# The opening of a fused layer on eight cores: order of the first weight and x requests, and a split first projection group

### Which function is being tuned?

```python
h = rmsnorm(r, g_mix)
proj = h @ w_in                       # columns: u | B | C | h
u = proj[..., :POOL_WIDTH]            # 512 columns: 4 groups of 128
bg, cg, hv = jnp.split(proj[..., POOL_WIDTH:], 3, axis=-1)
y_pool = pool_mix(u, ...)             # trailing means over 2, 4, 8, 16 rows
y_conv = bg * causal_dwconv(cg * hv)
r = r + concat([y_pool, y_conv]) @ w_out
# then the gated ConvFFN, the per-layer input embedding and the last RMSNorm
```

### Which lines change?

Unit 0 is requested right at the start, and units 1 to 3 when the first piece of x is in. Block 1's x waits for unit 2 instead of unit 0, and its first piece of four slices becomes two pieces of two. TensorE takes four of the eight sums of squares, then slices 0 to 3 of group u(0, 0), then the other four sums, then slices 4 to 7.

```diff
-X_PIECE = {0: (0, 0, 1, 1, 2, 2, 3, 3), 1: (4, 4, 4, 4, 5, 5, 8, 8), 2: (6,) * 4 + (7,) * 4, 3: (11,) * 8, 4: (10,) * 8}
+X_PIECE = {0: (0, 0, 1, 1, 2, 2, 3, 3), 1: (4, 4, 12, 12, 5, 5, 8, 8), 2: (6,) * 4 + (7,) * 4, 3: (11,) * 8, 4: (10,) * 8}
...
-        x_landed = [sem("x_landed%d" % i) for i in range(12)]
+        x_landed = [sem("x_landed%d" % i) for i in range(13)]
...
             def u_weighed_stage():
 
                 us = [unit(0, 0)]
-                for g in range(4):
-                    if g:
-                        us.append(unit(0, g))
+                side_by_side([(("u", 0, 0), (0,), us[0])], 0, 8, g_at, weighed_ready,
+                             after={3: lambda: ones("mix", 0)})
+                for g in range(1, 4):
+                    us.append(unit(0, g))
                     group(("u", 0, g), (0,), us[g], 8, g_at, weighed_ready)
...
-            ones("mix", 0)
+            ones("mix", 0, 4)
...
             e.dma_start(out=VEC[:, :], in_=vec_d).then_inc(vec_landed, 16)
+            weights(1)
             w.wait_ge(x_landed[0], 16)
-            weights(4)
+            weights(3)
...
             for q in range(4):
                 x_in(0, q, 2 * q, 2 * q + 2)
-            w.wait_ge(w_landed[0], 16)
-            x_in(1, 4, 0, 4)
+            w.wait_ge(w_landed[2], 16)
+            x_in(1, 4, 0, 2)
+            x_in(1, 12, 2, 4)
             x_in(1, 5, 4, 6)
             x_in(1, 8, 6, 8)
             x_in(2, 6, 0, 4)
```

### What did one profiled run look like?

One profiled execution on the slowest core, in us unless ns is written; L12 is line 12 of the kernel. 1 busy time (PEld: TensorE's weight loads), 2 busy tenths in 40 slices (PEclk: granted clock), 3 DMA queues, 4 the chain that ended last, 5 costly groups with the idle time before them and its releaser, 6 DMA issues.

```text
span 810.5 us, 12724 instructions; the slowest of 8 cores (808.2 to 810.5 us)
## 1 busy us (share of the span) xinstructions
PE 785.5 (97%) x4110; PEld 767.1 (95%) x4110; DVE 566.6 (70%) x841; ACT 355.3 (44%) x587; POOL 353.0 (44%) x442
## 2 busy tenths in 40 slices
PE   5999999999999999999999999999999999999994
PEld 3989999999999999999999999999999999999993
DVE  4688866977645775577654787885797786677466
ACT  3623344654204552454537555225552242355564
POOL 3641135344312445245448674237255154255552
PEclk9999999999999999999999999999999999999997
DMA  9862535073453225233355219684377946656524
GB/s 257 268 190 81 154 91 178 32 207 104 156 189 105 78 78 201 86 131 104 105 158 166 85 54 295 198 257 147 103 234 218 340 136 185 205 163 219 175 78 169
DMA packets 36063, 129.29 MB, mean 160 GB/s; under 512 B 4224, under 2 KB 6912, under 8 KB 35232
## 3 DMA queue, kind: packets, MB, share of 16 engines
q0 software_dynamic: 30928, 107.38, 42.8%
q1 hardware_dynamic: 5072, 21.10, 8.0%
HBM read 119.44 MB, written 9.88 MB: 160 GB/s over the span
## 4 chain that ended last, share of the span: by engine, by line
PE 88%; DVE 5%; DMA 3%; issue 1%; ACT 1%; POOL 1%; DVEq 0%; ACTq 0%; POOLq 0%; SPq 0%
PE PS L630 71%; PE PS L616 13%; PE PS L659 2%; PE PS L805 2%; DMA R<-xT 2%; DVE SCR L1238 1%; DMA WS<-wst 1%; DVE GB L1252 1%; ACT SCR L978 1%; DVE H L1119 0%; DVE R L1119 0%; DVE SCR L1231 0%; DVE SCR L1147 0%; POOL GB L1440 0%; POOL H L1489 0%
## 5 line engine op out<-in xcount | busy, mean ns | idle before, releaser
L630 PE MATMUL PS<-H,WS 128*128 128x418 f32 (+3 forms) x2560 | 495.0, 351 | 1.6 <-DVE GB L1252 1.3
L630 PEld LDWEIGHTS PS<-H,WS 128*128 128x128 f32 x2560 | 477.7, 188 | 9.3 <-issue 3.6
L1293 DVE SCALAR_TENSOR_TENSOR SCR<-PS,VEC,SCR 128x832 f32<-128x832 f32 (+3 forms) x288 | 247.2, 872 | 74.2 <-ACT SCR L1008 58.3
L1513 POOL TENSOR_TENSOR GB<-SCR 128x832 fp32r<-128x832 f32 (+3 forms) x72 | 112.3, 1560 | 200.9 <-DVE SCR L1293 125.5
L1008 ACT ACTIVATE SCR<-PS,VEC 128x832 f32<-128x832 f32 (+3 forms) x144 | 125.0, 875 | 115.4 <-PE PS L630 115.1
L1427 POOL DMA_DIRECT2D WS<-wst x204 | 111.9, 552 | 135.6 <-PE PS L630 95.9
L630 PE MATMUL PS<-GB,WS 128*128 128x416 f32 (+1 forms) x744 | 145.6, 352 | 1.5 <-DMA WS<-wst 1.4
L630 PEld LDWEIGHTS PS<-GB,WS 128*128 128x128 f32 x744 | 139.6, 189 | 4.0 <-issue 3.1
L616 PE MATMUL PS<-GB,WS 128*128 128x416 f32 (+1 forms) x552 | 107.6, 350 | 1.0 <-DVE GB L1180 1.0
L616 PEld LDWEIGHTS PS<-GB,WS 128*128 128x128 f32 x552 | 102.7, 188 | 2.6 <-issue 1.9
L1119 DVE SCALAR_TENSOR_TENSOR H<-R,VEC,PS 128x416 fp32r<-128x416 f32 (+1 forms) x104 | 61.4, 638 | 37.7 <-ACT PS L901 32.8
(11 more groups left out here) (88 smaller groups left out, 417.9 us busy)
## 6 DMA issues: line engine op xcount, KB each, us to landing
WS<-wst POOLq DMA_DIRECT2D x188, 512.0 KB, 5.5
yT<-R SPq DMA_DIRECT2D x4, 1664.0 KB, 8.7
WS<-wst POOLq DMA_DIRECT2D x16, 384.0 KB, 3.8
R<-xT SPq DMA_DIRECT2D x2, 1664.0 KB, 10.8
R<-xT SPq DMA_DIRECT2D x6, 416.0 KB, 7.6
R<-xT SPq DMA_DIRECT2D x3, 832.0 KB, 12.6
GB<-pT POOLq DMA_DIRECT2D x5, 416.0 KB, 3.7
SCR<-xT SPq DMA_DIRECT2D x1, 1664.0 KB, 13.3
```

What stands on the lines that cost most here:

```text
L630: ins = e.matmul(PS[:, homes.bank[name] + bi, 0:BN[c] + halo], lhs[:, k, :], rhs(c, k), start=k == 0, stop=k == nk - 1)
L1293: e.scalar_tensor_tensor(out=scr(A, S), in0=psv(bk, S, 2 - d, n + 2 - d), scalar=vcol(FW + 44 * (2 - d) + c), in1=scr(A, S), op0=ALU.mult, ...
L1513: e.tensor_tensor(out=g_wide(S, j - PARTS[pi][0]), in0=scr(A, S), in1=scr(V, S), op=ALU.mult).then_inc(pool_done, POOL.tick("g", j, S))
```

### What were the times without the change?

| what | value |
|---|---|
| time, median of 3 runs | 810.97 us (810.94 to 812.6) |
| profiled execution: time, span of its slowest core | 812.03 us, 810.5 us |
| spans of the eight cores | 808.2 to 810.5 us |
| TensorE busy | 785.5 us, 97% |
| VectorE / ScalarE / GpSimd busy | 70% / 44% / 44% |
| TensorE's share of the chain that ended last | 88% |
| mean granted TensorE clock, each core | 0.994 or 0.995 of 2.4 GHz |

### Did it help?

About level: a run takes 0.2% more time than it did.

The changed kernel took 813.04 us (median of 19 runs) against 811.13 us for the kernel before on the same chips. The ratio of the two is 1.002 with a 95% interval of 1.0013 to 1.0027: slower by 1.6 us, give or take 0.6. The forecast was 807.5 us.

The account below looks back on a forecast made before the run. TensorE, 97% busy, was taken to set the time, so a shorter opening counts in full: block 1 starting at 19.4 instead of 22.9 us saves 3.5, 811.0 - 3.5 = 807.5 us, range 805.8 to 809.8.

Parts of the forecast that it names:

- runs nearly without a gap: TensorE from block 1's start: stream stays dense, so the change is worth whatever it takes off the opening, 3.5 us.
- the first weight unit, asked for 3 us earlier, comes earlier: Opening: unit 0 requested about 3 us earlier, half of its group fits between the squares' sums; units land around 13.5 to 15.5 us.
- block 0's norm comes half a microsecond later: VectorE's eight applies of block 0 (4.55 us) come about half a microsecond later, leaving it free at 18.9 us.
- the forecast 19.4: TensorE's start of block 1, at 19.4 us instead of 22.9, once VectorE is free at 18.9: 3.5 us saved.
- a microsecond at block 1's start is a microsecond of the time: Block 1's start on TensorE: the 3.5 us saved there come off the whole time, 811.0 to 807.5 us.
- x of block 1 is requested near 14 us and x of block 2 is in by 27: DMA: block 1's first 0.4 MB lands near 17 to 18 us; x of blocks 1 and 2 by 27, TensorE needing it at 28.
- the other side: Block 1's first x piece lands at 22 us, block 2's later x starves TensorE for 2 us: 812.5 us; slower 0.04.
- the rows of the slowest core stand for all: Opening: VectorE's 3.95 us idle for block 1's x and TensorE's start at 22.90 us were taken as the basis.

Follow-up runs that it names:

- the split alone: Kernel before with only TensorE's order changed: four sums of squares, half of group u(0, 0), the other four sums, the other half; 811.20 us, ratio 1.000 (0.999 to 1.0009).

### Why was the prediction wrong?

The main cause of the measured loss is the wait in front of block 1's x. Put behind the third weight unit instead of the first, the request goes out near 16 us instead of 12.5, and block 2's x is in 3.2 us later (30.7 against 27.5 us, median over cores). With only that wait put back, everything else changed, the kernel took 810.6 and 811.4 us beside 811.4 for the kernel before and 813.0 for the changed one; with the early unit alone it took 811.5 us and with the split alone 811.2, against 811.3 for the kernel before beside them.

- **That TensorE "runs nearly without a gap" behind block 1's start, so that whatever the opening saves is saved in the end.** This step failed. Before the change a second path already held block 2's applies 1.4 us behind what TensorE's start allowed, so an earlier start alone should have gained little, though no run tested that. The path is this: GpSimd waits for block 2's x in its queue, then scales block 1's rows; VectorE needs the first of them for the pooling sums that stand between its applies (the multiplications by the norm) of blocks 1 and 2. In the changed kernel GpSimd's four row products ended at 42.7 us instead of 38.5 and ran beside VectorE's four pooling operations nearly to their end. These took 4.6 us (median over cores), where they took 4.0 before and 2.6 in the changed kernel with x requested as before. Block 2's applies began 2.1 us later, 0.2 to 0.3 us behind GpSimd's last product on every core, and over all runs a core's span grew by 0.9 us for a microsecond at that point. With two GpSimd adds taken out of that queue and x as late as ever, they began 1.5 us earlier and the time was 811.2 us (one execution); the kernel before gained too without these adds (809.9 us), for it has some of the same overlap.
- **That the first weight unit, asked for 3 us earlier, comes earlier.** It landed at 12.64 instead of 12.41 us. The DMA was already busy with block 0's x, and moved 246 GB/s between 5 and 10 us where it had moved 260. What the early unit took, block 0's last x lost: with the early unit alone it landed 2.5 us later. The DMA between 10 and 12 us on the slowest core (queue, packets, MB, share of 16 engines), first changed, then before:

```profile
q0 software_dynamic: 102, 0.36, 57.7%
q1 hardware_dynamic: 76, 0.22, 47.2%
```

```profile
q0 software_dynamic: 163, 0.61, 109.9%
q1 hardware_dynamic: 1, 0.00, 0.0%
```

  In the changed kernel both queues share these 2 us, where before x (q1) was done and weights (q0) had them alone. The Trainium skill, "DMA: Bandwidth & Descriptors", section on queues, rings and completion order, says that each DMA engine serves the queues that have work in turn, packet by packet; the traces agree in that 0.36 and 0.22 MB went side by side.
- **That block 0's norm comes half a microsecond later.** It came 3.5 us later (17.4 against 13.9). With the early unit alone it was 2.1 us, by the late x; with the split alone 3.4 us, since the last four sums of squares now stand behind a group that waits for weights until 12.8. The term was mis-sized by 3 us, and these are most of the 3.5 us by which block 1 started later than the forecast 19.4 (22.9; the median before was 21.4).
- **That a microsecond at block 1's start is a microsecond of the time.** It was not, so the late start does not explain the loss: with the split alone block 1 started 1.1 us later and the time was 811.2 us. Block 2's applies can begin some 18.2 us behind block 1's start on TensorE (18.1 with the split alone, 18.2 with all but the x request changed, 18.3 and 18.5 without the pair adds), and in the kernel before they began 19.6 us behind it, held by the overlap of GpSimd and VectorE. So 1.4 us of lateness were free there. Without the pair adds that hold is gone (18.3), and lateness is no longer free: there the changed kernel starts block 1 1.6 us later and is 1.6 us behind in core span.
- **That x of block 1 is requested near 14 us and x of block 2 is in by 27.** The request went out at 15.8 to 16.7, since the units landed later than the 13.5 to 15.5 us of the forecast. That was a slip in the sum: 3.9 MB at 260 to 338 GB/s from 3 us on gives 14.5 to 18 us. Between 16 and 18 us the DMA moved 0.13 to 0.29 MB by core instead of 0.58 to 0.72, and block 2's x was used at 30.7. Late landing of x was in the prediction only as the other side, and there as 2 us of TensorE's own wait; its 812.5 us came near the measured time, but the way by GpSimd was not seen. In the changed kernel TensorE waited for x behind block 1's start on two cores only (0.4 and 0.8 us).
- **That the rows of the slowest core stand for all.** They came from an odd core. The 3.95 us that VectorE idled for block 1's x, and the start at 22.90, were those of the slowest core. On the other seven the idle time was 1.4 to 2.3 us and the start 20.6 to 21.7. Even had all the rest held, 19.4 us would have saved 2 us, not 3.5.

What stays open: with the late request x also moved slower between 20 and 24 us (about 0.5 MB in 2 us on most cores looked at, with either size of piece, against 0.65 with the early request). No run tells why. Nor does one tell why VectorE's first pooling sum takes 1.2 us on some cores and up to 2.7 on others beside GpSimd's products.

### What carries over to other kernels?

An engine that waits for a transfer in its queue makes everything behind it wait too, also what has nothing to do with the transfer; before moving a transfer later, list what stands behind its waits on every engine. An earlier request brings data earlier only if the DMA has room at that time; here it took it from the input that the next step needed. Read an opening from all cores: the slowest core of a profile can be slow by a start that the others don't have.

### What did the runs show of the hardware?

VectorE and GpSimd hold each other up in elementwise products on SBUF. Beside GpSimd's products (1.08 us each when alone) VectorE's 128 x 832 operation took 1.72 us instead of 1.02, one of 128 x 15 took 1.05 instead of 0.17, and GpSimd's four products took 5.82 us instead of 4.22. The Trainium skill, "SBUF — State Buffer", section on the two separate sides, describes a port pair that a GpSimd operation or a VectorE operation with two SBUF inputs holds for its whole length while the other is blocked; the 128 x 15 operation, longer by 0.88 us, agrees with that and not with sharing by bandwidth.

Taking two GpSimd adds out of the path and giving TensorE two more matmuls made the kernel before faster: 809.88 us, 0.9983 of it (0.9974 to 0.9992). The adds had saved TensorE two matmuls, 0.4 us, and cost 1.1 us at block 2's applies (40.95 against 39.81 us, medians over cores).
